# Slot order and start-up order of an expert-weight ring in a one-core hybrid encoder block

**Profile.** One profiled execution on the slowest core, in us unless ns is written; L12 is line 12 of the kernel. 1 busy time (PEld: TensorE's weight loads), 2 busy tenths in 40 slices (PEclk: granted clock), 3 DMA queues, 4 the chain that ended last, 5 costly groups with the idle time before them and its releaser, 6 DMA issues.

```text
span 1224.2 us, 13305 instructions
## 1 busy us (share of the span) xinstructions
PE 1135.1 (93%) x5383; PEld 525.2 (43%) x5383; DVE 426.7 (35%) x953; ACT 152.2 (12%) x332; POOL 0.6 (0%) x7
## 2 busy tenths in 40 slices
PE   3999999999999999999999999999989898899996
PEld 1588678866333333333333343333333333232332
DVE  3467336524723142331313142331313131313133
ACT  1111132301110101101010111101010101010102
POOL 0000000000000000000000000000000000000000
PEclk9999999997999999999999999999999999999899
DMA  9997953277999999999999999999999999999993
GB/s 339 368 384 300 393 194 116 91 287 284 360 424 429 427 428 429 427 427 428 428 428 428 427 427 427 428 428 428 428 427 428 427 427 427 428 427 429 428 424 128
DMA packets 49055, 465.60 MB, mean 380 GB/s; under 512 B 5466, under 2 KB 6220, under 8 KB 21100
## 3 DMA queue, kind: packets, MB, share of 16 engines
q1 hardware_dynamic: 45592, 461.09, 90.5%
q10 hardware_dynamic: 3412, 3.74, 1.0%
HBM read 463.77 MB, written 1.05 MB: 380 GB/s over the span
## 4 chain that ended last, share of the span: by engine, by line
PE 70%; DMA 23%; ACT 3%; DVE 2%; issue 1%; SPq 0%; ACTq 0%; DVEq 0%
PE ps L892 25%; DMA arena<-in_w_gate_up 22%; PE ps L916 13%; PE ps L621 8%; PE ps L880 5%; PE ps L923 3%; PE ps L748 2%; PE ps L770 2%; PE ps L703 2%; PE ps L834 2%; ACT arena L1224 1%; PE ps L615 1%; ACT arena L1217 1%; PE ps L584 1%; PE ps L669 1%
## 5 line engine op out<-in xcount | busy, mean ns | idle before, releaser
L892 PE MATMUL ps<-arena 128*64 128x512 f32 x2048 | 453.8, 597 | 18.7 <-DMA arena<-in_w_gate_up 18.0
L892 PEld LDWEIGHTS ps<-arena 128*64 128x64 f32 x2048 | 142.7, 137 | 326.3 <-issue 286.6
L916 PE MATMUL ps<-arena 128*64 128x512 f32 x1024 | 228.5, 599 | 10.3 <-ACT arena L1217 10.3
L1656 DVE TENSOR_SCALAR arena<-ps 128x512 f32<-128x512 f32 x32 | 22.1, 691 | 439.6 <-PE ps L892 439.6
L916 PEld LDWEIGHTS ps<-arena 128*64 128x64 f32 x1024 | 71.0, 138 | 146.0 <-issue 132.2
L1213 ACT ACTIVATE arena<-arena 128x512 f32<-128x512 f32 x32 | 20.1, 630 | 747.3 <-DVE arena L1656 747.3
L621 PE MATMUL ps<-arena 128*128 128x256 f32 x448 | 97.7, 379 | 0.0
L621 PEld LDWEIGHTS ps<-arena 128*128 128x128 f32 x448 | 84.9, 190 | 13.9 <-issue 2.6
L1698 DVE TENSOR_TENSOR arena<-ps,arena 64x512 f32<-64x512 f32 x64 | 44.1, 689 | 125.0 <-PE ps L916 124.3
L880 PEld LDWEIGHTS ps<-arena 128*128 128x128 f32 x512 | 58.4, 192 | 12.2 <-issue 12.2
L880 PE MATMUL ps<-arena 128*128 128x128 f32 x512 | 61.4, 278 | 0.0
(11 more groups left out here) (248 smaller groups left out, 624.4 us busy)
## 6 DMA issues: line engine op xcount, KB each, us to landing
arena<-in_w_gate_up SPq DMA_DIRECT2D x128, 2048.0 KB, 37.9
arena<-in_w_down SPq DMA_DIRECT2D x62, 2048.0 KB, 36.1
arena<-in_w_ada SPq DMA_DIRECT2D x12, 2048.0 KB, 17.2
arena<-in_w_in SPq DMA_DIRECT2D x10, 2048.0 KB, 16.3
arena<-in_w_mix_out SPq DMA_DIRECT2D x2, 2048.0 KB, 8.9
arena<-in_w_down SPq DMA_DIRECT2D x4, 1024.0 KB, 41.6
arena<-in_w_hy_out SPq DMA_DIRECT2D x1, 2048.0 KB, 14.8
arena<-in_w_attn_out SPq DMA_DIRECT2D x1, 2048.0 KB, 19.4
```

The source lines that it names most:

```text
L892: last = mm(ps[64 * h:64 * h + 64, 4 + b, :], hTp[:, k, s * 64:(s + 1) * 64], w[:, o:o + 512], start=False, stop=(k == KD - 1))
L916: last = mm(ps[64 * h:64 * h + 64, out_bank, :], lhs, rows[:, qq * D + h * 512:qq * D + (h + 1) * 512], start=(q == 0), stop=(q == 7))
```

**Timings so far.**

| what | before |
|---|---|
| time, median of 3 | 1224.4 us (1218.56 to 1225.47) |
| the profiled execution: time, span | 1226.03 us, 1224.2 us |
| granted TensorE clock, mean | 0.987 |
| TensorE busy | 1135.1 us, 93% |
| DMA, mean over the span | 380 GB/s |
| gate_up matmuls (line 892), 32 experts | 453.8 us busy |
| down matmuls (line 916), pairs 0 to 14 and loop | 228.5 us busy |
| TensorE waiting for gate_up weights at line 892 | 18.0 us in 16 waits, longest 1.3 us |

**Computes.**

```python
y_hy, y_at = hyena_branch(...), diff_attention(...)          # mixer branches
merged = sig(g0) * (y_hy @ w_hy_out) + sig(g1) * (y_at @ w_attn_out)
x = x + gate1 * (merged @ w_mix_out)
h = rms_norm(x, norm_ffn_g) * (1 + scale2) + shift2
logits = h @ w_router + b_router                             # top 4 of 32 experts
gu = xb @ w_gate_up[e] + b_gate_up[e]                        # 1024 x 2048 per expert
y = ((clip(up) + 1) * min(gate, 7) * sigmoid(1.702 * gate)) @ w_down[e] + b_down[e]
x = x + gate2 * sum_of_weighted(y)
out = rms_norm(x, final_norm_g)
```

**Change tried.** Slots are put in another order: a slot over the key and score buffers comes fourth and is filled as soon as the attention's value products are done; the two slots over the hyena buffers come before the mix slots. The merged sum goes to the norm's columns buffer and its temporary to another buffer, so that the hyena buffers come free as products are done. The second mix weight block is held by column halves, and the slot over it (the fourth gate_up block of expert 1) is filled by halves. Block 11, the first reuse of a slot, is also sent by halves, the first after half of block 0. In the norm before the router, the two row norms are computed together after the last residual. Three of the four products that put x1 into the output accumulators move from before and between the ranks to after the first expert's gate_up, the fourth to after its transposes. The down bias moves from after pair 14 to the start of pair 12. Rows 0 to 127 of the output are stored from ScalarE's queue.

```diff
-        merged = at("ur", 0, 2048).rearrange("p (c t) -> p c t", c=KD)
+        merged = at("ht").rearrange("p (c t) -> p c t", c=KD)
...
-        slots = [in8, span("dft", 0, 4096), in9, hy, att, span("ur", 4096, 4096), span("kt", 0, 4096), mix0, mix1,
-                 span("ur", 0, 4096), span("x", 0, 4096)]
+        slots = [in8, span("dft", 0, 4096), in9, span("kt", 0, 4096), hy, att, span("ur", 4096, 4096), span("ur", 0, 4096),
+                 mix0, mix1, span("x", 0, 4096)]
+        HALVED = 9
...
+            sp.wait_ge(S["o_ps"], 2 * HEADS)
+            gate_up(place(0, 3), 0, 3)
             wait_used(blocks[-4])
-            gate_up(place(0, 3), 0, 3)
             down(place(0, DA), 0, 0)
+            down(place(0, DA + 1), 0, 1)
+            sp.wait_ge(S["pj_sb"], 4)
+            gate_up(place(0, B0), 1, 0)
             sp.wait_ge(S["pj_sb"], KD)
-            down(place(0, DA + 1), 0, 1)
+            gate_up(place(0, B0 + 1), 1, 1)
...
+            sp.wait_ge(S["half_used"], 1)
+            sp.dma_start(first_again[:, 0:2048], w_dn[1, 1][:, 0:2048]).then_inc(S["half_in"], 16)
             free(0, DB + 1)
-            down(place(0, DB + 1), 1, 1)
+            sp.dma_start(first_again[:, 2048:4096], w_dn[1, 1][:, 2048:4096]).then_inc(landed, 16)
...
             biases(0)
-            add_x1(1, 0)
-            add_x1(1, 1)
             pe.wait_ge(S["m01_rdy"], 1)
             ranks(0, M01).then_inc(S["rank_ps"], 1)
-            add_x1(0, 0)
...
-            pe.wait_ge(S["exc_sb"], 1)
-            add_x1(0, 1)
+            add_x1(1, 0)
+            add_x1(1, 1)
+            add_x1(0, 0)
...
-            down_a(0)
+            pe.wait_ge(S["act_rdy"], 1)
+            act_transpose()
+            pe.wait_ge(S["exc_sb"], 1)
+            add_x1(0, 1)
+            pe.wait_ge(S["actT_rdy"], 1)
+            down([place(0, DA + c) for c in range(NC)])
...
             def pair_of(p):
+                if p == FIXED - 3:
+                    down_bias()
...
             for p in range(1, FIXED):
                 pair_of(p)
-            down_bias()
...
-            row_rstd(0)
+            columns_in(1, 2)
             residual(1, 768, 256, 5, 5)
-            columns_in(1, 2)
-            row_rstd(1)
+            v.wait_ge(S["x1_sq"], 2 * TT)
+            row_halves = ss4.rearrange("p (t h) -> p t h", t=TT)
+            step(V.tensor_tensor(ss, row_halves[:, :, 0], row_halves[:, :, 1], ALU.add))
+            rstd(rs, ss, D)
```

More of the change, by code:

```diff
@@ L265, in build @@
             s_ps s_sb negm_rdy exp_done a_rdy aT_ps aT_sb o_ps o_sq on_rdy oT_ps oT_sb
-            rb_ps rb_sb pj_ps pj_sb gat_rdy mix_ps x1_rdy x2_rdy x1_sq  x1T_ps bc_sb x1T_dve x1T_act exc_sb
+            rb_ps rb_sb pj_ps pj_sb gat_rdy mix_ps x1_rdy out0_done x1_sq  x1T_ps bc_sb x1T_dve x1T_act exc_sb
             log_ps top_rdy top_exp m_rdy rank_ps cnt_ps cnt_sb ex_ps g_all gt_ps gt_sb tables sel0_rdy m01_rdy ga0_act ga0_dve
@@ L269, in build @@
             g_rdy sig_rdy act_rdy actT_rdy y_rdy ga_sb pt_sb sel_rdy wt_rdy mask_rdy
-            sc_part fin_sq fin_rs fin_act fin_rdy loop_y dve_step act_step dve_loop pool_step""".split()
+            sc_part fin_sq fin_rs fin_act fin_rdy loop_y dve_step act_step dve_loop half_used half_in""".split()
         S = {n: sem(n) for n in names}
@@ L320, in block_source @@
                 return a["w_attn_out"][0].rearrange("(k p) n -> p k n", p=P)
-            return a["w_mix_out"][0, 512 * i:512 * (i + 1), :].rearrange("(k p) n -> p k n", p=P)
+            rows = a["w_mix_out"][0, 512 * i:512 * (i + 1), :]
+            return rows.rearrange("(k p) (h n) -> h p k n", p=P, h=2) if i else rows.rearrange("(k p) n -> p k n", p=P)
         def block_view(b):
             kind = b[0]
+            if b == ("mix", 1, 0):
+                return ring[where[b] % 6].rearrange("p (h k n) -> p h k n", h=2, k=4)
             k = {"ada": 2, "in": 8, "hy": 4, "att": 4, "mix": 4}[kind]
@@ L345, in place @@
                 n = PAIR * p + i
-                return slots[n % NS], s_slot[n % NS], 16 * (n // NS + 1)
+                return slots[n % NS], s_slot[n % NS], 16 * (n // NS + 1) + 16 * (n % NS == HALVED)
             k = fixed_slot[i]
-            return slots[k], s_slot[k], p * 16 + 16 * (uses_before[k] + 1 - FIXED)
+            return slots[k], s_slot[k], p * 16 + 16 * (uses_before[k] + 1 - FIXED + (k == HALVED))
         def piece(c):
@@ L391, in _ @@
                     wait_used(blocks[n - 6])
-                sp.dma_start(block_view(b), block_source(b)).then_inc(s_front[n % 6], 16)
+                if b == ("mix", 1, 0):
+                    for h in range(2):
+                        sp.dma_start(block_view(b)[:, h, :, :], block_source(b)[h]).then_inc(s_front[n % 6], 16)
+                else:
+                    sp.dma_start(block_view(b), block_source(b)).then_inc(s_front[n % 6], 16)
                 if n == 0:
@@ L417, in _ @@
             gate_up(place(0, 2), 0, 2)
+            sp.wait_ge(S["o_ps"], 2 * HEADS)
+            gate_up(place(0, 3), 0, 3)
             wait_used(blocks[-4])
-            gate_up(place(0, 3), 0, 3)
             down(place(0, DA), 0, 0)
+            down(place(0, DA + 1), 0, 1)
+            sp.wait_ge(S["pj_sb"], 4)
+            gate_up(place(0, B0), 1, 0)
             sp.wait_ge(S["pj_sb"], KD)
-            down(place(0, DA + 1), 0, 1)
+            gate_up(place(0, B0 + 1), 1, 1)
             sp.dma_start(b_down[64:64 + E, :], a["b_down"][0]).then_inc(S["bd_in"], 16)
-            gate_up(place(0, B0), 1, 0)
             wait_used(blocks[-2])
-            gate_up(place(0, B0 + 1), 1, 1)
+            gate_up(place(0, B0 + 2), 1, 2)
+            dst, landed, _ = place(0, B0 + 3)
+            sp.wait_ge(S["mix_ps"], 3)
+            sp.dma_start(dst[:, 0:2048], w_gu[1, 3][:, 0:2048]).then_inc(landed, 16)
             wait_used(blocks[-1])
-            gate_up(place(0, B0 + 2), 1, 2)
-            gate_up(place(0, B0 + 3), 1, 3)
+            sp.dma_start(dst[:, 2048:4096], w_gu[1, 3][:, 2048:4096]).then_inc(landed, 16)
             sp.wait_ge(S["x1_rdy"], 5)
@@ L471, in expert_of @@
                 return sp.value_load(table_i[0:1, bass.ds(index, 1)], min_val=0, max_val=E - 1)
+            first_again, landed, _ = place(0, DB + 1)
+            sp.wait_ge(S["half_used"], 1)
+            sp.dma_start(first_again[:, 0:2048], w_dn[1, 1][:, 0:2048]).then_inc(S["half_in"], 16)
             free(0, DB + 1)
-            down(place(0, DB + 1), 1, 1)
+            sp.dma_start(first_again[:, 2048:4096], w_dn[1, 1][:, 2048:4096]).then_inc(landed, 16)
             for p in range(1, FIXED):
@@ L483, in _ @@
             sp.dma_start(fgB, a["final_norm_g"][:].partition_broadcast(P)).then_inc(S["fg_in"], 16)
-            def store(t, h):
-                sp.dma_start(out[0, t * P:(t + 1) * P, 512 * h:512 * (h + 1)], fin[:, t, 512 * h:512 * (h + 1)])\
+            for n, h in enumerate((1, 0)):
+                sp.wait_ge(S["fin_rdy"], n + 1)
+                sp.dma_start(out[0, P:2 * P, 512 * h:512 * (h + 1)], fin[:, 1, 512 * h:512 * (h + 1)])\
                     .then_inc(S["out_done"], 16)
[L488 to L496, removed]
+            sp.wait_ge(S["out0_done"], 16 * 2)
+            sp.wait_ge(S["out_done"], 16 * 2)
         @block.gpsimd
@@ L516, in front_in @@
                 n = where[b]
-                pe.wait_ge(s_front[n % 6], 16 * (n // 6 + 1))
+                pe.wait_ge(s_front[n % 6], 16 * (n // 6 + 1) + 16 * (b == ("mix", 1, 0)))
                 return block_view(b)
@@ L769, in mixed @@
             def mixed(t, c0, n, k):
-                return mm(bank(7 if c0 == 768 else 2 * t + c0 // 512, n), merged[:, k, t * P:(t + 1) * P],
-                          mix[k // 4][:, k % 4, c0:c0 + n], start=(k == 0), stop=(k == KD - 1), skip_group_check=True)
+                w = mix[0][:, k, c0:c0 + n] if k < 4 else mix[1][:, c0 // 512, k - 4, c0 % 512:c0 % 512 + n]
+                return mm(bank(7 if c0 == 768 else 2 * t + c0 // 512, n), merged[:, k, t * P:(t + 1) * P], w,
+                          start=(k == 0), stop=(k == KD - 1), skip_group_check=True)
             pe.wait_ge(S["pj_sb"], 6)
@@ L886, in gate_up_block @@
                 pe.wait_ge(landed, count)
+                first = isinstance(p, int) and p + s + j == 0
                 for kk in range(2):
@@ L893, in gate_up_block @@
                                       w[:, o:o + 512], start=False, stop=(k == KD - 1))
+                    if first and kk == 0:
+                        last.then_inc(S["half_used"], 1)
                 last.then_inc(S["consumed"], 1)
@@ L993, in down_b @@
                 pe.wait_ge(S["ga_sb"], p * 2 + 2)
+                if isinstance(p, int) and p == 0:
+                    pe.wait_ge(S["half_in"], 16)
                 down([place(p, DB + c) for c in range(NC)])
-            down_a(0)
+            pe.wait_ge(S["act_rdy"], 1)
[4 more added lines that the diff above has]
+            down([place(0, DA + c) for c in range(NC)])
```

(5 more changed lines are left out.)

**Estimate beforehand.** The expert weight stream was taken to bound the kernel from about 327 us to the last 80 us, its start set by first consumption. 1224.4 - 3.0 (start) - 3.7 (down bias) - 0.2 (stores) = 1217.5 us, range 1212 to 1223.

**Effect.** Faster: a run takes 0.65% less time than it did.

The change takes the kernel from 1223.51 us (median of 7 runs, 1218.56 to 1225.94) to 1215.31 us (7 runs, 1213.18 to 1217.06). The ratio is 0.9935, with an interval of 0.9916 to 0.9954: 8.2 us faster by the medians.

What follows compares the result with a forecast made beforehand.

Steps and rivals of the forecast that it cites:

- the slot order and the halves buy little: Before the experts start: slots are already full, so another filling order and mix weights by halves buy little by themselves.
- the start of consumption sets the stream: At the first expert: how early TensorE consumes its blocks starts the stream for good; both move by 3 us.
- What the start-up takes off: Serial stretch ahead of the gather: 4.5 us of work removed, less 1.5 us for the clock, leaving 3 us.
- the x1 products ahead of the ranks: Two products taking 3.78 us from 289.39, though the ranks' mask is there at 290.14: about 3.0 us come off.
- the one between ranks and gather: The x1 product between ranks and gather: moving it gives perhaps 0.8 us.
- the residual: At 282.10 us, where it stood behind one row's norm: about 0.7 us come off.
- a longer stretch at 1.2 GHz: Gather and block 0: with fewer matmuls ahead, some may still run at 1.2 GHz; 1.5 us taken off the gain.
- the moved products only fill a wait: In the first expert: the three moved products fill a wait for the activation of about 3 us.
- the down bias gives its 3.67 us at the end: After TensorE's last wait for weights at 1134.7: moving the bias to pair 12, where TensorE has slack, gives 3.7 us.
- the stores give 0.2 us: Output stores: about 0.2 us gained.
- The strongest way to the other side: Clock stays at 1.2 GHz through first gate_up and half its down: 18 us more against 8 gained, near 1235; slower 0.08.

**Why the prediction came out, and which of its terms did not.**

The forecast was 1217.5 us, 6.9 us faster than the 1224.4 us it started from; measured were 1215.3 us, 8.2 us faster than the 1223.5 us of the same comparison. By the medians of kernels with one part each, the start gave 3.9 us where the forecast had 3.0, and the end 4.6 us where it had 3.7. **The cause is two parts of the diff of about equal size: the x1 products that were moved out of the serial stretch ahead of the first gather, and the down bias that was moved out of the end.** With the start-up changes alone (x1 products and common row norm) the kernel took 1219.75 us against 1223.61 us, ratio 0.9965; with the down bias moved alone it took 1218.98 us, ratio 0.9970. With the x1 products moved alone it took 1220.48 us, ratio 0.9966. With the slot order and the halves alone, which give the change its name, it took 1224.43 us, ratio 0.9996 (0.9978 to 1.0013). The three ratios multiply to 0.9931, and the whole change has 0.9935, so there is no sign that the slots add something once the start is earlier; a kernel with everything but the slots was not run.

- **That the slot order and the halves buy little: shown.** The slots were already full before the experts began, in before (4 GB/s from 300 to 304 us) as after (0 GB/s from 290 to 293 us). Filling them sooner only lengthens the standstill. The first reuse by halves shortens it at its end, but the next blocks wait for TensorE again.
- **That the start of consumption sets the stream: shown.** From the first gate_up matmul to the gather of pair 14, 14 pairs later, all six traces (before, the whole change and four kernels with a part of it) took 838 to 839 us, wherever it began.
- **What the start-up takes off: its terms were right but for the clock, whose term was mis-sized.** The forecast had 3.0 us for the x1 products ahead of the ranks, 0.8 us for the one between ranks and gather and 0.7 us for the residual. The traces of before and after have 2.98 us (the ranks waited 3.04 us after the mask, now 0.06), 1.02 us (1.91 against 0.89 us from the ranks to the gather) and 0.67 us (6.41 against 5.74 us from the transposes of the first row block to the last ones of the second). From this it took 1.5 us for a longer stretch at 1.2 GHz, the half clock. In these two traces that term had the wrong sign. The half-clock stretch of before ran from about 285 to 298 us; in after it began later behind the transposes and ended at about 293 us, so the 24 router matmuls took 2.61 us on the chain and not 3.86 us. This outweighs the 0.38 us by which the ranks, and the 0.44 us by which the gather, came out longer; both now start on an idle TensorE. From those first transposes to the first gate_up matmul the time shrank by 5.1 us, from 22.9 to 17.8 us. With the start-up alone, the half clock did reach into the first gate_up block, for 2 us, which cost 1 us (4.62 against 3.65 us).
- **How much the start can gain hangs on the clock, which the forecast did not weigh.** The x1 products of before ran at half clock. In the trace with the slot order and halves alone, which has the start-up order of before, the clock came back 6.5 us sooner and the same stretch took 19.8 us, only 2.0 us more than 17.8. The 3.9 us of the medians lie between 2.0 and 5.1, and below the 4.7 us of the three terms; the sign of the clock's term over many runs stays open.
- **That the moved products only fill a wait: too little.** They did fill it (TensorE had idled 2.7 us there), and the down behind it then took 7.0 us where it had taken 8.8 us. In three kernels with the wait filled it took 7.0 to 7.1 us, in three without 8.7 to 8.8 us. Little of this reached the end: from the first gate_up to the gather of pair 14 the former took 837.8 to 838.2 us, the latter 838.5 to 838.9 us.
- **That the down bias gives its 3.67 us at the end: the size was about right by luck, the account was not.** Two effects that the forecast did not name pull against each other. 1.45 us of it come back as a wait for VectorE's copy of the last down product, which the bias had covered. Against that the matmuls behind it run at full clock: bias rows and gate_up of pair 15 took 1.92 + 16.23 us on the chain and now take 1.09 + 13.88 us, 3.2 us less. In the traces 3.67 - 1.45 + 3.2 is 5.4 us; from the gather of pair 14 to the last scatter the time fell from 73.7 to 68.3 us. The first effect alone would have left 2.2 us. The slack in pair 12 that the forecast relied on is real: with the bias there, the stream's 838 us did not grow.
- **That the stores give 0.2 us: not seen.** From the last scatter to the end the traces have 12.1 us before and 12.2 us after.
- **The strongest way to the other side**, a clock that stays at 1.2 GHz through the first expert and costs 18 us, did not come: in no kernel without the x1 products ahead of the gather did the half clock last past the first block.

By the traces alone the change would be worth 5 to 6 us at the start-up and 5.4 us at the end, more than the 8.2 us of the medians. The traces are one execution each, and the stretches at half clock differ between executions of the same instructions: with the slots alone the clock came back 6.5 us sooner than before and saved 3 us that the median of 12 runs does not show. The mean granted clock of every run is known, and the time goes with it: of 35 runs of the kernel before, the three at 0.994 took 1217.8 to 1218.6 us and the 13 at 0.990 took 1222.9 to 1225.8 us. It is not what made the change faster, as the clock was 0.991 on average over those 35 runs and over the 7 of the change. Which stretch was long in which run stays open. The terms apart from the clock's changes (about 4.7 us at the start, 2.2 us at the end, together 6.9 us) and the medians (3.9 and 4.6 us) agree within the intervals of the latter (2.3 to 6.4 and 1.5 to 6.0 us).

**What to carry to other kernels.**

Where a stream of weights bounds the kernel and its buffers are already full when the consumer starts, look for what delays the first consumption, not for earlier transfers; here four harmless-looking products on the consumer's queue, moved alone, gave the whole kernel 3.1 us by the medians. Work that is owed some time but not now belongs in a wait, and best where the engine has slack against the bound: the eight matmuls of the down bias, moved alone from behind the last wait for weights to pair 12, gave 4.6 us by the medians, part of it the clock of the matmuls behind them. Before such work is counted as a gain at its old place, look which wait it had covered there.

**What the runs showed of the hardware.**

Stretches at half clock cost about as much as the waits that were in question. The granted clock was at 0.50 or 1.00, and values between in longer windows are mixtures: a 128-row, 512-column float32 product took 0.93 us in one (3.71 us for four on the chain of before, at 289 us) and 0.455 us in the other (3.64 us for eight, at 1173 us):

```profile
289.46 3.71 PE ps L829 x4
...
1173.53 3.64 PE ps L923 x8
```

This agrees with the Trainium skill, "TensorE: Matmul & The Clock Gate" (What's actually happening), by which the gate passes all or half of the pulses.

In five of six traces the clock fell to half within or right after the eight matmuls of bias rows (line 834 of before) that follow the eight of the down bias (line 970), all with 32 rows of weights: in four at the end of pair 14, in one, with the down bias moved alone, at pair 12 (granted clock 0.55 from 976 to 981 us). TensorE was busy without a gap there; the gate_up behind took 15.2 to 16.6 us on the chains where it takes 13.88 us at full clock. In the trace of the whole change the clock did not fall there (1.00 from 965 to 985 us), so the order of these instructions makes it likely and does not force it. Which of the two groups brings it about was not tried; the bias rows alone, behind an ordinary down, ran at full clock in the same traces (1.02 to 1.09 us for eight).
